# Splitting the conformer output and the residual straight from PSUM, and a new order of splits between heads and MLP

**Profile.** How to read it: one execution, slowest core, us unless ns; L and a number is a source line. 1 busy time by engine, 2 the same in 40 slices (tenths; PEclk the granted TensorE clock), 3 DMA queues, 4 the chain that set the end, 5 groups by cost and what they waited for, 6 DMA issues and landing times.

```text
span 322.8 us, 4391 instructions; the slowest of 8 cores (318.3 to 322.8 us)
## 1 busy us (share of the span) xinstructions
PE 286.3 (89%) x1693; PEld 255.4 (79%) x1693; DVE 250.9 (78%) x289; ACT 175.2 (54%) x227; POOL 115.5 (36%) x114
## 2 busy tenths in 40 slices
PE   6889299999999888989993998577999999999992
PEld 5889198999999887988993996456788888888871
DVE  2999994757699999888929896656977597877874
ACT  2755647552331513606544593363977858867743
POOL 0662552002114998888017267541060410000000
PEclk9999877999999999999997799685999999999998
DMA  7947642342116201002273319944799999999921
GB/s 158 284 133 177 192 148 69 132 130 72 60 41 218 61 15 64 2 1 65 67 260 130 114 35 326 315 147 174 220 293 341 333 339 340 342 340 338 335 99 66
DMA packets 11845, 56.30 MB, mean 174 GB/s; under 512 B 1448, under 2 KB 2600, under 8 KB 7216
## 3 DMA queue, kind: packets, MB, share of 16 engines
q1 hardware_dynamic: 11824, 56.02, 54.2%
HBM read 55.49 MB, written 0.52 MB: 173 GB/s over the span
## 4 chain that ended last, share of the span: by engine, by line
DVE 23%; PE 23%; DMA 20%; POOL 15%; ACT 10%; issue 8%; SPq 0%; ACTq 0%; POOLq 0%; DVEq 0%
DMA raw_r<-in_w 10%; POOL dw L570 7%; PE ps L1336 6%; DMA raw_x<-in_w 5%; POOL conf L568 5%; ACT slot L803 5%; PE ps L1337 5%; PE ps L1338 5%; DVE slot L1176 5%; DMA x_raw<-in_xt 4%; DVE x L919 4%; PE ps L1431 2%; DVE wv_lo L905 2%; DVE hn_lo L1275 1%; DVE dw L1009 1%
## 5 line engine op out<-in xcount | busy, mean ns | idle before, releaser
L1336 PE MATMUL ps<-wv_hi,x 128*116 128x256 f32 (+1 forms) x144 | 43.0, 298 | 10.5 <-ACT v_raw L621 6.6
L1176 DVE TENSOR_TENSOR slot<-raw_r,slot 128x2048 fp32r<-128x2048 f32 (+1 forms) x21 | 44.6, 2138 | 7.8 <-ACT slot L803 7.6
L803 ACT ACTIVATE slot<-raw_r 128x2048 fp32r<-128x2048 f32 (+1 forms) x23 | 40.2, 1762 | 17.9 <-DMA raw_r<-in_w 9.1
L1337 PE MATMUL ps<-wv_lo,x 128*116 128x256 f32 (+1 forms) x144 | 41.4, 287 | 0.0
L1338 PE MATMUL ps<-wv_hi,x 128*116 128x256 f32 (+1 forms) x144 | 41.4, 287 | 0.0
L1336 PEld LDWEIGHTS ps<-wv_hi,x 128*116 128x116 f32 x144 | 26.5, 184 | 12.0 <-ACT v_raw L621 6.8
L803 ACT ACTIVATE slot<-raw_x 128x2048 fp32r<-128x2048 f32 x15 | 28.5, 1910 | 12.6 <-DMA raw_x<-in_w 12.6
L1176 DVE TENSOR_TENSOR slot<-raw_x,slot 128x2048 fp32r<-128x2048 f32 x12 | 28.8, 2404 | 6.5 <-ACT slot L803 6.5
L1336 PE MATMUL ps<-x,w_hi 128*128 128x348 f32 x96 | 31.6, 329 | 0.7 <-DVE w_lo L895 0.7
L1337 PE MATMUL ps<-x,w_hi 128*128 128x348 f32 x96 | 30.8, 321 | 0.0
L1338 PE MATMUL ps<-x,w_lo 128*128 128x348 f32 x96 | 30.8, 321 | 0.0
(11 more groups left out here) (217 smaller groups left out, 733.2 us busy)
## 6 DMA issues: line engine op xcount, KB each, us to landing
raw_r<-in_w SPq DMA_DIRECT2D x21, 1024.0 KB, 10.6
raw_x<-in_w SPq DMA_DIRECT2D x15, 1024.0 KB, 10.0
raw<-in_w SPq DMA_DIRECT2D x19, 512.0 KB, 4.1
x_raw<-in_xt SPq DMA_DIRECT2D x8, 290.0 KB, 3.6
x_raw<-in_xt SPq DMA_DIRECT2D x8, 232.0 KB, 5.3
raw<-in_w_v SPq DMA_DIRECT2D x3, 520.0 KB, 5.9
raw<-in_w_v SPq DMA_DIRECT2D x2, 260.0 KB, 4.6
h<-in_x_own SPq DMA_DIRECT2D x1, 512.0 KB, 7.5
```

Of the source, the lines that this page charges most:

```text
L803: nc.scalar.activation(slot2[m % SLOT2][:, 0, c], raw2[raw2_slot(m)][:, c], ACT.Copy).then_inc(hi2_done, 1)
L1176: nc.vector.tensor_tensor(t[:, 1, c], raw2[raw2_slot(m)][:, c], t[:, 0, c].bitcast(F32), ALU.subtract).then_inc(lo2_done, 1)
L1336: nc.tensor.matmul(dst, stat[0], mov[0], start=first, stop=False)
L1337: nc.tensor.matmul(dst, stat[0], mov[1], start=False, stop=False)
```

**Starting point.**

- time, median of 3 runs: 324.54 us (324.42 to 324.72)
- the profiled execution: span of its slowest core: 322.8 us (cores 318.3 to 322.8)
- PE busy: 286.3 us (89%)
- DVE busy: 250.9 us (78%)
- ACT busy: 175.2 us (54%)
- POOL busy: 115.5 us (36%)
- HBM read: 55.49 MB

**Reference program.**

```python
def reference(x, ...):            # D_MODEL 1024, SEQ 1024, DEPTH 1, float32
    ...
    hn = _rmsnorm(h, mix_norm_g[l])
    proj = hn @ w_in[l]
    q, k, v, f_logit, conf_a, conf_gate, sc_b, sc_c, sc_u = jnp.split(proj, splits, axis=-1)
    attn = _fox_attention(q, k, v, log_f)                      # 8 heads x 64
    glu = conf_a * jax.nn.sigmoid(conf_gate)
    dw = _causal_dwconv(glu, w_conf_dw[l]) + b_conf_dw[l]
    conf = jax.nn.silu(_layernorm(dw, conf_ln_g[l], conf_ln_b[l])) @ w_conf_pw[l] + b_conf_pw[l]
    sc = sc_b * _causal_dwconv(sc_c * sc_u, w_sc_conv[l])      # short convolution, 3 taps
    h = h + jnp.concatenate([attn, conf, sc], axis=-1) @ w_out[l]
    hn = _rmsnorm(h, mlp_norm_g[l])
    h = h + jnp.square(jax.nn.relu(hn @ w_mlp1[l])) @ w_mlp2[l]   # 4096 hidden
    ...
    return _rmsnorm(h, final_norm_g)[:, N_META:]
```

**Modification.** The conformer output's high part is written by ScalarE straight from PSUM with its bias, and its low part by VectorE from PSUM (bias added, high part subtracted), one instruction per 128 channels, without the float32 tile between. The residual's transposes go to four banks (0, 1, 4, 5), two blocks of channels in each; its gain is applied as ScalarE's scale in the high part and inside VectorE's low part, one instruction per 128 channels, and `h32` is gone. ScalarE splits piece 0 behind stream 17 instead of before the conformer output, piece 2 behind exp 7, weights 7 before piece 3, and piece 7 after the norm's sum. The low splits of pieces 3 and 5 go from GpSimd to VectorE, and GpSimd does piece 0 between ring entries 17 and 18. The second short convolution's sums leave the keys' tile `k32` for one that lies over the spent `s_hi` and `s_lo`, so two waits go away (`kev_lo` and, for piece 3, `sc_step`).

```diff
--- before.py
+++ after.py
@@ -88,7 +88,7 @@
 WARM_UP = 11
 TWO_SLOTS = 3
 POOL_RING = (6, 9, 14, 16, 17, 18)
-POOL_LO = (0, 3, 5, 11, 17)
+POOL_LO = (0, 11, 17)
 
 
 def raw2_slot(m):
@@ -245,18 +245,20 @@
         at[0] = max(at[0], end_l)
         sc_tap = sb("sc_tap", [P, P], F32)
 
-        sc_s = [sb("sc_s", [P, 3, SC_W], F32), k32[:, 0:3 * SC_W].rearrange("p (i c) -> p i c", i=3)]
+        sc_s = [sb("sc_s", [P, 3, SC_W], F32)]
         sc_cu = sb("sc_cu", [P, SC_W], F32)
         sc32 = sb("sc32", [P, P], F32)
         dw_odd = sc32
-        s_hi = sb("s_hi", [P, 2, P], F32R)
+        R_S = at[0]
+        sc_s += [sb("sc_s1", [P, 3, SC_W], F32, R_S)]
+        s_hi = sb("s_hi", [P, 2, P], F32R, R_S)
         s_lo = sb("s_lo", [P, 2, P], F32R)
+        assert 3 * SC_W * 4 <= 4 * P * 4
         conf32 = sb("conf32", [P, 2, P], F32)
         tap = silu = conf32
         o_sum = sb("o_sum", [P, 2, P], F32)
         R_R = max(at[0], end_e)
-        h32 = sb("h32", [P, KT, P], F32, R_E)
-        hn_hi = sb("hn_hi", [P, KT, P], F32R)
+        hn_hi = sb("hn_hi", [P, KT, P], F32R, R_E)
         hn_lo = sb("hn_lo", [P, KT, P], F32R)
         at_hi = sb("at_hi", [P, 2, HALF], F32R)
         at_lo = sb("at_lo", [P, 2, HALF], F32R)
...
@@ -322,7 +324,7 @@
             return 6 + FILL_NO[name] % 2
 
 
-        bank_read = {"ssq": (std_done, 2), "q": (q_evac, 1), "qt": (q_ready, 4), "lnt": (ln_step, 4), "lnb": (z_done, 2), "pw": (conf_bias, 2)}
+        bank_read = {"ssq": (std_done, 2), "q": (q_evac, 1), "qt": (q_ready, 4), "lnt": (ln_step, 4), "lnb": (z_done, 2), "pw": (conf_ready, 2)}
         for i in range(NC3):
             bank_read[f"bc{i}"] = (bc_evac, BC.index(i) + 1)
             for p in range(PAIRS):
@@ -421,8 +423,9 @@
         def three_chunks(t):
             return t.rearrange("p (b c) -> p b c", b=NC3)
 
-        def g_of(first, k0, n):
-            return prm[:, first + k0:first + k0 + n].unsqueeze(2).broadcast_to([P, n, P])
+        def h_channels(k):
+
+            return ps[:, (0, 1, 4, 5)[k // 2], P * (k % 2):P * (k % 2 + 1)]
 
         block = ctx.enter_context(nc.Block())
@@ -580,9 +583,10 @@
             for i in range(2):
                 nc.gpsimd.tensor_copy(x_sc[:, i, :, :], x_last(SC0)[:, i].bitcast(F32)).then_inc(sc_copied, 1)
                 pool.wait_ge(sc_copied, i + 1)
+            split_ring(SC_E[1, 0])
+            split_ring(SC_E[1, 1])
             split_lo2(0)
-            for i in range(3):
-                split_ring(SC_E[1, i])
+            split_ring(SC_E[1, 2])
             short_product(1)
             short_conv(1)
             for m in POOL_LO[1:]:
@@ -796,40 +800,37 @@
                         act.wait_ge(sc_copied, 2)
                 elif m == 3:
                     act.wait_ge(t_done, HEADS)
-                    act.wait_ge(sc_step, 2 * SC_STEPS)
                 elif m == 4:
                     act.wait_ge(pv_done, HEADS)
                 for c in split_parts(m)[parts]:
                     nc.scalar.activation(slot2[m % SLOT2][:, 0, c], raw2[raw2_slot(m)][:, c], ACT.Copy).then_inc(hi2_done, 1)
 
-            split_hi2(0)
             key_hi(3, (0,))
 
             act.wait_ge(fill_done, FILL_NO["pw"] + 1)
             for o in range(2):
-                nc.scalar.activation(conf32[:, o, :], ps[:, bank("pw"), P * o:P * (o + 1)], ACT.Identity,
-                                     bias=prm[:, B_PW + o:B_PW + o + 1]).then_inc(conf_bias, 1)
-            act.wait_ge(conf_bias, 2)
-            nc.scalar.activation(mix_hi[:, 4:6, :], conf32[:, :, :], ACT.Copy).then_inc(conf_hi, 1)
+                nc.scalar.activation(mix_hi[:, 4 + o, :], ps[:, bank("pw"), P * o:P * (o + 1)], ACT.Identity,
+                                     bias=prm[:, B_PW + o:B_PW + o + 1]).then_inc(conf_hi, 1)
             weights_hi(4)
             stream(16)
             exp(5)
             key_hi(3, (1,))
             stream(17)
+            split_hi2(0)
             weights_hi(5)
             key_hi(3, (2,))
             mixed_hi(1)
             stream(18)
             exp(6)
             split_hi2(1)
+            exp(7)
             split_hi2(2)
-            exp(7)
             weights_hi(6)
             nc.scalar.preload_act_table_set("sqrt_and_others")
+            weights_hi(7)
             split_hi2(3)
-            weights_hi(7)
+            mixed_hi(2)
             short_hi(1)
-            mixed_hi(2)
             split_hi2(4, slice(0, 1))
             mixed_hi(3)
             split_hi2(4, slice(1, 2))
@@ -837,13 +838,16 @@
 
 
             for i in range(2):
-                act.wait_ge(h32_done, i + 1)
-                nc.scalar.activation(hn_hi[:, 4 * i:4 * i + 4, :], h32[:, 4 * i:4 * i + 4, :], ACT.Copy).then_inc(hhi_done, 1)
-                split_hi2(6 + i)
+                act.wait_ge(ht_done, i + 1)
+                for k in range(4 * i, 4 * i + 4):
+                    nc.scalar.activation(hn_hi[:, k, :], h_channels(k), ACT.Copy, scale=prm[:, G2 + k:G2 + k + 1]).then_inc(hhi_done, 1)
+                if i == 0:
+                    split_hi2(6)
             act.wait_ge(h_done, 2)
             nc.scalar.activation(squares[:, :], h[:, :], ACT.Square, accum_out=h_ss[:, 0:1]).then_inc(hss_done, 1)
             act.wait_ge(hss_done, 1)
             nc.scalar.activation(h_std[:, 0:1], h_ss[:, 0:1], ACT.Sqrt, scale=1.0 / D, bias=eps[:, :]).then_inc(hstd_done, 1)
+            split_hi2(7)
 
             def hidden(q):
@@ -991,8 +995,6 @@
 
                 name = f"sc{j}{i}"
                 dve.wait_ge(fill_done, FILL_NO[name] + 1)
-                if j:
-                    dve.wait_ge(kev_lo, 3 * PAIRS)
                 nc.vector.tensor_reduce(sc_s[j][:, i, :], ps[:, bank(name), 0:2 * SC_W].rearrange("p (a c) -> p c a", a=2), AX.X, ALU.add).then_inc(sc_evac, 1)
 
             def conv_taps(taps):
@@ -1226,8 +1228,10 @@
             nc.vector.tensor_tensor(s_lo[:, :, :], silu[:, :, :], s_hi[:, :, :].bitcast(F32), ALU.subtract).then_inc(s_ready, 1)
             out_sum(3)
             key_evac(3, 1)
-            dve.wait_ge(conf_hi, 1)
-            nc.vector.tensor_tensor(mix_lo[:, 4:6, :], conf32[:, :, :], mix_hi[:, 4:6, :].bitcast(F32), ALU.subtract).then_inc(conf_ready, 1)
+            for o in range(2):
+                dve.wait_ge(conf_hi, 2)
+                nc.vector.scalar_tensor_tensor(mix_lo[:, 4 + o, :], ps[:, bank("pw"), P * o:P * (o + 1)], prm[:, B_PW + o:B_PW + o + 1],
+                                               mix_hi[:, 4 + o, :].bitcast(F32), ALU.add, ALU.subtract).then_inc(conf_ready, 1)
             row_max(5)
             key_lo(3, (0,))
             weights_lo(4)
@@ -1246,17 +1250,18 @@
             row_max(7)
             short_evac(1, 1)
             short_evac(1, 2)
-            split_lo2(1)
             normalize(7)
             weights_lo(6)
-            split_lo2(2)
+            split_lo2(1)
             out_sum(6)
             weights_lo(7)
+            mixed_lo(2)
+            split_lo2(2)
+            out_sum(7)
+            mixed_lo(3)
+            split_lo2(3)
             short_lo(1)
-            mixed_lo(2)
-            out_sum(7)
             split_lo2(4, slice(0, 1))
-            mixed_lo(3)
 
 
             dve.wait_ge(s_h, 16)
@@ -1265,27 +1270,23 @@
                 dve.wait_ge(wo_done, i + 1)
                 nc.vector.tensor_tensor(h[:, HALF * i:HALF * (i + 1)], ps[:, 6 + i, :], h[:, HALF * i:HALF * (i + 1)], ALU.add).then_inc(h_done, 1)
 
-            def gained(i):
-                dve.wait_ge(ht_done, i + 1)
-                nc.vector.tensor_tensor(h32[:, 4 * i:4 * i + 4, :], ps[:, i, :].rearrange("p (k c) -> p k c", c=P), g_of(G2, 4 * i, 4),
-                                        ALU.mult).then_inc(h32_done, 1)
-
             def gained_lo(i):
-                dve.wait_ge(hhi_done, i + 1)
-                nc.vector.tensor_tensor(hn_lo[:, 4 * i:4 * i + 4, :], h32[:, 4 * i:4 * i + 4, :], hn_hi[:, 4 * i:4 * i + 4, :].bitcast(F32),
-                                        ALU.subtract).then_inc(hlo_done, 1)
+
+                for k in range(4 * i, 4 * i + 4):
+                    dve.wait_ge(hhi_done, k - k % 2 + 2)
+                    nc.vector.scalar_tensor_tensor(hn_lo[:, k, :], h_channels(k), prm[:, G2 + k:G2 + k + 1],
+                                                   hn_hi[:, k, :].bitcast(F32), ALU.mult, ALU.subtract).then_inc(hlo_done, 1)
 
             residual(0)
             split_lo2(4, slice(1, 2))
-            gained(0)
             gained_lo(0)
             residual(1)
-            gained(1)
+            split_lo2(5)
             gained_lo(1)
             split_lo2(6)
-            split_lo2(7)
             dve.wait_ge(hstd_done, 1)
             nc.vector.reciprocal(h_rstd[:, 0:1], h_std[:, 0:1]).then_inc(hrstd_done, 1)
+            split_lo2(7)
 
             def hidden_lo(q):
                 dve.wait_ge(athi_done, q + 1)
@@ -1585,7 +1586,7 @@
                     if k >= 6:
                         pe.wait_ge(sc_ready, k - 5)
```

(19 more changed lines are left out.)

**Predicted.** Waits between engines were taken to bound the kernel between the last heads and the MLP; terms of 5.0, 2.2, 3.4 and 2.0 us sum to 12.6 us, less 1.1 us reserve, giving 313.0 us, range 309.5 to 317.5 us.

**Effect.** Run time went down by 2.5%.

The changed kernel takes 316.52 us (median of 4 runs, 316.04 to 316.80) against 324.63 us before (4 runs): ratio 0.9745, 95% interval 0.9723 to 0.9768. That is 8.1 us less, inside the predicted range but 3.5 us above the predicted 313.0 us.

What follows compares the result with a forecast made beforehand.

Steps and rivals of the forecast that it cites:

- Term 1: Before the conformer output and head 4's weights: splitting piece 0 behind stream 17 closes TensorE's 5.35 us idle; 5.0 us gained.
- Terms 2 and 3: Short convolution: weights 7 start earlier, piece 3 on VectorE returns about half, 2.2 us; residual before the MLP, 3.4 us.
- Term 3: Residual before the MLP: PSUM reads by channel and piece 5 on VectorE let the first MLP product follow closely; 3.4 us.
- Term 4: MLP's first 5.3 us at granted clock 0.50: without the pause before it most of the loss goes; 2.0 us.
- The reserve of 1.1 us for new waits: Kept back from the summed gains for new waits among VectorE's added splits; 1.1 us.
- The other side, 326 us by waits that only move,: Pieces 3 and 5 on VectorE and GpSimd's late piece 0 hold up later steps; end at 326 us; slower given 0.04.

**Why the prediction was right in direction and 3.5 us too far.**

The prediction was 313.0 us with a range of 309.5 to 317.5 us, faster at 0.93; measured were 316.5 us against 324.6 us before.

The main cause of the 8.1 us: GpSimd's splits no longer run beside VectorE instructions that read two operands from SBUF on TensorE's path. Up to scores 7 this is shown (scores 5, scores 7, weigh 4 and weigh 7 are TensorE's matmuls for these heads, the milestones used below): with the conformer output led through its float32 tile again and piece 0 split early again the kernel took 320.6 us (4.1 us more), and scores 7 started 22.06 us after scores 5, against 22.41 us before the change and 17.79 us with it. Behind weigh 7 it is shown as well that owners matter: with the low halves of pieces 3 and 5 put back on GpSimd the kernel took 320.1 us (3.5 us more by the medians, 4.6 us by the ratios), and lost them between weigh 7 and the first MLP product. These losses must not be added up to the gain, though. In the new order GpSimd's split of piece 3 hit VectorE's split of piece 2, which it did not meet before, and that run took 19.2 us from weigh 7 to the first MLP product, where the kernel before took 15.2 us and the changed one 13.6 us. A second cause, 2.8 us between scores 7 and weigh 7, is argued from the rows and not from a run of its own (below).

- **Term 1, 5.0 us for piece 0 behind stream 17.** The size was near: up to scores 7, 4.6 us were won (22.41 us after scores 5 before the change, 17.79 us with it). The cause was wrong. The prediction blamed ScalarE's wait for piece 0 and its split ahead of the conformer output. With piece 0 alone put back early the kernel took 315.8 us, level with 316.5 us within the intervals. What had made that order costly was the one low half of the conformer output, which read two SBUF tiles beside GpSimd's split: 3.36 us, against 0.42 us with GpSimd idle, and VectorE's row maximum stood behind it. Read from PSUM it took 0.61 us beside the same split. Either part alone is enough, since with the conformer output through its tile and piece 0 late the kernel took 316.5 us. The prediction named the 3.36 us "beside GpSimd" but did not ask what it was worth. That the size of this term came out near is luck in part.
- **Terms 2 and 3, 2.2 us for weights 7 and 3.4 us for the residual.** Together 4.4 us came instead of 5.6 us: from scores 7 to weigh 7 the stage shrank by 2.8 us (16.97 to 14.14 us), from weigh 7 to the first MLP product by 1.6 us (15.15 to 13.55 us). That weights 7 could start earlier fits the rows: ScalarE's stand of 5.50 us behind GpSimd's short convolution and TensorE's of 3.91 us before weigh 7 are gone. No run put ScalarE's old order back, so this is not shown by itself; but the stage stayed short with pieces 3 and 5 on GpSimd (14.3 us) and with the conformer output and piece 0 as before (13.6 us), so neither of these made it. That piece 3 on VectorE would give part back was right too: TensorE stood 3.18 us in the output projection behind it. Term 3 named two parts as its cause, and only one counts: with the residual by its float32 tile again the kernel took 316.3 us, so the split from PSUM channel by channel is worth nothing measurable here; what held its low half at 3.67 us before was GpSimd's split of piece 5 (0.69 us for the same instruction in that run).
- **Term 4, 2.0 us of half clock at the MLP's start: the step that failed.** The clock did come back: over the first 5.3 us of the MLP it was 0.50 before on seven of the eight cores (0.68 on the other) and 1.00 after on all eight. But the time from the first MLP product to the end of the last hardly changed: 97.3 to 96.9 us on the mean of the eight cores, 97.1 to 98.3 us on the slowest core of each profile, so the term was 0.4 or -1.2 us where +2.0 us were forecast. The prediction let the loads follow, and they did: from piece 11 on they went out 8.2 to 10.5 us earlier on the slowest core; but TensorE's start had moved by 9.6 us already, and a faster clock on top asks for weights that are not there. From 220 us on the DMA engines are busy almost all the time, the weights arrive at 301 to 351 GB/s, and TensorE overtakes them: every core stood at piece 17 (0.55 to 1.98 us), the slowest for 1.98 us, with a granted clock of 0.86 over a stretch of 10 us. With the second half of each weight piece from 8 on not loaded (so that the MLP's values are wrong) the same instructions took 94.1 us for that stage and the kernel 312.5 us, 4.0 us less. How much of the stand at piece 17 is the load and how much GpSimd's split of 4.58 us behind it stays open.
- **The rest.** The reserve of 1.1 us for new waits nearly covered what terms 1 to 3 fell short (10.6 us forecast, 9.05 us won at the first MLP product); the 3.5 us are almost wholly the 3.2 us of term 4. On the slowest cores 9.05 - 1.2 is 7.9 us, against 8.1 us measured. The loads of pieces 9 to 12 went out 5.9 to 10.1 us earlier, where 7 to 15 us were forecast.
- **The other side, 326 us by waits that only move,** did not come, but one of its moves was seen in small: piece 3 on VectorE held up the short convolution's low half (the 3.18 us above). GpSimd's late split of piece 0 cost something too, in a place that was not named: it stretched a key split from 1.24 to 2.74 us, and TensorE stood 1.45 us before scores 7.

The pairs of slow instructions all have the form that the Trainium skill, SBUF — State Buffer, "Who interferes with whom", describes: a VectorE instruction with two SBUF inputs contends with a GpSimd instruction that reads SBUF, and one with at most one SBUF input, outside the 2-port performance modes, does not. The traces agree: 6.42 against 2.28 us and 3.38 against 0.42 us for two SBUF operands, and 0.61 us beside GpSimd's split, as without it, for one operand from PSUM.

The Trainium skill, DMA: Bandwidth & Descriptors, "Specifications", gives about 358 GB/s as the limit of HBM for one core; the 335 to 351 GB/s of the changed kernel's slices from 244 to 298 us are near it.

**What to carry to other kernels.**

Look for each GpSimd instruction at what VectorE does beside it: if that reads two operands from SBUF and TensorE waits for it, GpSimd's help can cost more than it saves (4.14 us lost on VectorE to spare it 2.28 us here). Reading one operand from PSUM, or moving the GpSimd instruction in time, each cured the same collision here, so their gains do not add. And a gain ahead of a stage fed by a full DMA stream only counts as far as the stream's own start moves; price the stage by its loads before booking a faster clock in it.

**What the runs showed of the hardware that was not expected.**

- A VectorE split overlapped by GpSimd's took nearly the sum of the two alone: 6.42 us, against 2.28 + 4.54 = 6.82 us, while GpSimd's own time stayed at 4.54 us. VectorE's instruction did its work only when GpSimd's was over: where GpSimd had started first, it ended 2.14, 1.08 and 0.29 us after GpSimd's end, and the same instruction alone takes 2.28, 1.22 and 0.42 us.
- With full loads the MLP stage took 96.1 to 98.3 us on the eight cores of the changed kernel, with half the bytes from piece 8 on 94.1 to 94.2 us. The spread of the cores' whole spans is a weaker sign, as 2.8 us of it stand already at scores 5 in the changed kernel's profile: 4.1 to 5.7 us in its four runs, 1.7 to 4.7 us in the four runs with half the bytes.
